# Value products of an attention stage in three split passes over 256 queries

### What is the reference?

```python
q, k, v = jnp.split(h @ w_in, [ATTN_HEADS * HEAD_DIM, (ATTN_HEADS + KV_HEADS) * HEAD_DIM], axis=-1)
q = rms_norm(q.reshape(b_, s_, ATTN_HEADS, HEAD_DIM), qn_g)      # k likewise, then both rotated
...
def block(qblk):                                                  # 128 queries
    sc = jnp.einsum('bqkgd,bskd->bkgqs', qblk, k).astype(jnp.float32) * scale
    pr = jax.nn.softmax(sc, axis=-1).astype(v.dtype)
    return jnp.einsum('bkgqs,bskd->bqkgd', pr, v)
...
return x + o @ w_out
```

### What was edited?

The steps of a head are ordered prompt 0 and 1, sample 0 and 1, prompt 2 and 3, in three items of 256 queries. ScalarE's copy of the transposed probabilities now makes a high part of type fp32r, and VectorE subtracts it from PSUM into a low part one slot later (`flip_low`); the values are split in the same way once per key/value head. The value products become `product3` over 256 queries. The bank of the transposes and the value products wait for the low part (`pT_lo`) where they waited for the copy (`pT_read`).

```diff
@@ -184,12 +184,11 @@
 
 STEPS, ITEMS, LAST_STEP = [], [], []
 for _h in range(AH):
-    for _s, _len in ((0, SEQ), (SEQ, DEC)):
-        for _q in range(_len // P):
-            STEPS.append((len(ITEMS), _h, _s, _len, _q))
-        ITEMS.append((_h, _s, _len))
+    for _s, _len, _q in ((0, SEQ, 0), (SEQ, DEC, 0), (0, SEQ, 2)):
+        STEPS += [(len(ITEMS), _h, _s, _len, _q), (len(ITEMS), _h, _s, _len, _q + 1)]
+        ITEMS.append((_h, _s, _len, _s + _q * P))
         LAST_STEP.append(len(STEPS) - 1)
-HEAD_STEPS = len(STEPS) // AH
+HEAD_STEPS, HEAD_ITEMS = len(STEPS) // AH, len(ITEMS) // AH
 
 
 
@@ -217,12 +216,15 @@
         for _r in range(HEAD_STEPS):
             _t = _j * HEAD_STEPS + _r
             _put(_at + 11 + _r + LAG, "flip", _t)
+            _put(_at + 12 + _r + LAG, "flip_low", _t)
             if _t in LAST_STEP:
                 _put(_at + 13 + _r + LAG, "values", LAST_STEP.index(_t))
                 _put(_at + 14 + _r + LAG, "result", LAST_STEP.index(_t))
 for _i, (_n, _kind, _j) in enumerate(QK):
     _at = 8 * (_n + 1)
     if _kind == "q":
+        if _j == AH // KVH - 1:
+            _put(_at + 11 + HEAD_STEPS, "values_split", 1)
         for _r in range(HEAD_STEPS):
             _put(_at + 11 + _r, "scores", _j * HEAD_STEPS + _r)
         for _r in range(HEAD_STEPS):
@@ -293,6 +295,7 @@
         middle = at("middle", [FG, 2, 2], fresh(FG * 4 * 4))
         negmax = at("negmax", [2, 2], fresh(32))
         expsum = at("expsum", [2, 2], fresh(32))
+        sample_lo_at = fresh(2 * 2 * P * 4)
         assert place[0] <= nc.sbuf_usable_end, (place[0], nc.sbuf_usable_end)
         ident, mask = tab[:, 0, :], tab[:, 1:3, :]
 
@@ -328,13 +331,18 @@
         wave = at("wave", [2, FG, TT, FW], A, F32R)
 
         kpair = at("kpair", [KVH, 2, TOK], Dreg, F32R)
-        v_c = at("v_c", [TT, KVH * HD], Dreg + 4 * KB3)
+        v_turned = at("v_turned", [TT, HD], Dreg + 5 * KB3)
+        v_hi = [at("v0_hi", [TT, HD], Dreg + 4 * KB3, F32R), at("v1_hi", [TT, HD], Dreg, F32R)]
+        v_lo = [at("v0_lo", [TT, HD], B + 14 * KB3, F32R), at("v1_lo", [TT, HD], Dreg + KB3, F32R)]
         v_flat = [T[5], sumsq]
         ropes = at("ropes", [2, TOK], Dreg + 6 * KB3)
         probs = [T[5], sumsq, upw]
         probs = [probs[0][:, 0:SEQ], probs[1][:, 0:SEQ], probs[2][:, :, :].rearrange("p a b -> p (a b)")]
-        probsT = [at("probs_t", [4, SEQ], Dreg + 8 * KB3),
-                  at("sample_t", [7, TOK], T_AT[5])[:, 0:7:6, SEQ:TOK]]
+        QW = 2 * P
+        probs_hi = [at("probs_hi", [4, QW], Dreg + 8 * KB3, F32R),
+                    at("sample_hi", [7, TOK], T_AT[5], F32R)[:, 0:7:6, SEQ:TOK]]
+        probs_lo = [at("probs_lo", [4, QW], Dreg + 8 * KB3 + 4 * QW * 4, F32R),
+                    at("sample_lo", [2, QW], sample_lo_at, F32R)]
 
         raw_more = at("w_raw_more", [2, KT, P], B + 2 * max(CHUNKS) * KB3)
         raws = [raw[:, 0, :, :], raw[:, 1, :, :], raw_more[:, 0, :, :], raw_more[:, 1, :, :]]
@@ -431,8 +439,9 @@
         qk_cos, qk_sum, qk_hi, qk_lo = sem("qk_cos"), sem("qk_sum"), sem("qk_hi"), sem("qk_lo")
         s_done, s_max, s_neg, s_exp, s_inv, s_norm = (sem("s_done"), sem("s_max"), sem("s_neg"), sem("s_exp"),
                                                       sem("s_inv"), sem("s_norm"))
-        pT_done, pT_read, pv_done, pv_hi, pv_lo = (sem("pT_done"), sem("pT_read"), sem("pv_done"), sem("pv_hi"),
-                                                   sem("pv_lo"))
+        pT_done, pT_hi, pT_lo, pv_done, pv_hi, pv_lo = (sem("pT_done"), sem("pT_hi"), sem("pT_lo"), sem("pv_done"),
+                                                        sem("pv_hi"), sem("pv_lo"))
+        v_halved, v_split = sem("v_halved"), sem("v_split")
         input_passed = sem("input_passed")
         y_turned, y_first, y_second = sem("y_turned"), sem("y_first"), sem("y_second")
         y_stored = sem("y_stored")
@@ -1025,7 +1034,7 @@
                 ln = STEPS[j][3]
                 pe.wait_ge(s_norm, j + 1)
                 if j >= 2:
-                    pe.wait_ge(pT_read, j - 1)
+                    pe.wait_ge(pT_lo, j - 1)
                 elif j == 1:
                     pe.wait_ge(vT_read, HEADS + KVH)
                 for m in range(ln // P):
@@ -1033,14 +1042,15 @@
                 last.then_inc(pT_done, 1)
 
             def values(a):
-                h, s0, ln = ITEMS[a]
-                kv = h // (AH // KVH)
-                pe.wait_ge(pT_read, LAST_STEP[a] + 1)
+                h, s0, ln, _ = ITEMS[a]
+                kv, sample = h // (AH // KVH), int(s0 > 0)
+                pe.wait_ge(v_split, kv + 1)
+                pe.wait_ge(pT_lo, LAST_STEP[a] + 1)
                 if a:
                     pe.wait_ge(pv_lo, a)
                 for m in range(ln // P):
-                    last = pe.matmul(values_bank[:, 0:ln], v_c[:, s0 // P + m, kv * HD:(kv + 1) * HD],
-                                     probsT[a % 2][:, m, 0:ln], start=m == 0, stop=m == ln // P - 1)
+                    last = product3(values_bank[:, 0:QW], v_hi[kv][:, s0 // P + m, :], v_lo[kv][:, s0 // P + m, :],
+                                    probs_hi[sample][:, m, :], probs_lo[sample][:, m, :], m == 0, m == ln // P - 1)
                 last.then_inc(pv_done, 1)
 
             def between(slot):
@@ -1059,6 +1069,7 @@
                         pe.wait_ge(unit_read, reads(BASE["c"] + slot // 8 - 1))
                         if i:
                             pe.wait_ge(vT_read, HEADS + i)
+                            pe.wait_ge(v_split, i)
                         for m in range(TT):
                             last = pe.transpose(unit_ps[:, 1, m // HT, (m % HT) * P:(m % HT + 1) * P],
                                                 v_flat[i][:, m * P:(m + 1) * P], ident)
@@ -1078,7 +1089,7 @@
                     moving = pairB if kind == "o" else pairA
                     for k in range(kt * (slot % 4) // 4, kt * (slot % 4 + 1) // 4):
                         if kind == "o":
-                            pe.wait_ge(pv_lo, 2 * (k + 1))
+                            pe.wait_ge(pv_lo, HEAD_ITEMS * (k + 1))
                         if j == 0:
                             pe.wait_ge(h_lo, KT + k + 1)
                         tokens = slice(half * HALF, (half + 1) * HALF)
@@ -1431,15 +1442,21 @@
             def flipped(j):
                 a, _, _, ln, qt = STEPS[j]
                 act.wait_ge(pT_done, j + 1)
-                if a >= 2:
-                    act.wait_ge(pv_done, a - 1)
-                act.activation(probsT[a % 2][:, 0:ln // P, qt * P:(qt + 1) * P],
-                               flip_bank(j)[:, 0:ln].rearrange("p (m q) -> p m q", q=P), ACT.Copy).then_inc(pT_read, 1)
+                earlier = a - (1, 3, 2)[a % HEAD_ITEMS]
+                if earlier >= 0:
+                    act.wait_ge(pv_done, earlier + 1)
+                act.activation(probs_hi[int(ln == DEC)][:, 0:ln // P, qt % 2 * P:(qt % 2 + 1) * P],
+                               flip_bank(j)[:, 0:ln].rearrange("p (m q) -> p m q", q=P), ACT.Copy).then_inc(pT_hi, 1)
+
+            def values_halved():
+
+                act.wait_ge(s_done, AH // KVH * HEAD_STEPS)
+                act.activation(v_hi[1][:, :, :], v_turned[:, :, :], ACT.Copy).then_inc(v_halved, 1)
 
             def result_hi(a):
-                h, s0, ln = ITEMS[a]
+                h, _, _, q0 = ITEMS[a]
                 act.wait_ge(pv_done, a + 1)
-                act.activation(pairB[:, h, 0, s0:s0 + ln], values_bank[:, 0:ln], ACT.Copy).then_inc(pv_hi, 1)
+                act.activation(pairB[:, h, 0, q0:q0 + QW], values_bank[:, 0:QW], ACT.Copy).then_inc(pv_hi, 1)
 
             def gained_ropes(kind, turn):
 
@@ -1470,7 +1487,9 @@
                     elif what == "values":
                         result_hi(i)
                     elif what == "values_turn":
-                        values_turned(HEADS + i + 1, unit_ps[:, 1, :, 0:HALF], v_c[:, :, i * HD:(i + 1) * HD])
+                        values_turned(HEADS + i + 1, unit_ps[:, 1, :, 0:HALF], (v_turned if i else v_hi[0])[:, :, :])
+                    elif what == "values_split":
+                        values_halved()
                 if slot - PREP_SLOT.get(slot // 8 - 1, 0) in range(8, 8 * len(C_UNITS) + 1, 8):
                     ahead(BASE["c"] + j)
             project("c_out", 1)
@@ -1991,10 +2010,31 @@
                                   ALU.mult).then_inc(s_norm, 1)
 
             def result_lo(a):
-                h, s0, ln = ITEMS[a]
+                h, _, _, q0 = ITEMS[a]
                 dve.wait_ge(pv_hi, a + 1)
-                dve.tensor_tensor(pairB[:, h, 1, s0:s0 + ln], values_bank[:, 0:ln],
-                                  pairB[:, h, 0, s0:s0 + ln].bitcast(F32), ALU.subtract).then_inc(pv_lo, 1)
+                dve.tensor_tensor(pairB[:, h, 1, q0:q0 + QW], values_bank[:, 0:QW],
+                                  pairB[:, h, 0, q0:q0 + QW].bitcast(F32), ALU.subtract).then_inc(pv_lo, 1)
+
```

(26 more changed lines are left out.)

### What does the profiler show before the change?

How to read it: one execution, slowest core, us unless ns; L and a number is a source line. 1 busy time by engine, 2 the same in 40 slices (tenths; PEclk the granted TensorE clock), 3 DMA queues, 4 the chain that set the end, 5 groups by cost and what they waited for, 6 DMA issues and landing times.

```text
span 1633.3 us, 23688 instructions
## 1 busy us (share of the span) xinstructions
PE 1594.1 (98%) x9384; PEld 1544.4 (95%) x9384; DVE 1046.8 (64%) x1620; ACT 662.2 (41%) x1068; POOL 81.1 (5%) x50
## 2 busy tenths in 40 slices
PE   6999899999999999999999999999999999999998
PEld 5999889989999999999999888798999999999998
DVE  5433665776775587477654666677677747756764
ACT  4532224453343244144332666555424414423431
POOL 3000100000000000000122221000000000000000
PEclk9999999999999999999999999999999999999999
DMA  4122002222222122212223211031231221221222
GB/s 139 52 65 53 26 26 66 60 70 62 69 76 78 58 72 85 71 52 72 84 69 91 56 41 39 12 91 53 65 89 54 84 71 52 72 84 52 78 78 77
DMA packets 197293, 108.11 MB, mean 66 GB/s; under 512 B 5536, under 2 KB 195104, under 8 KB 197184
## 3 DMA queue, kind: packets, MB, share of 16 engines
q1 hardware_dynamic: 195520, 104.61, 22.8%
q0 software_dynamic: 288, 1.57, 0.3%
q10 hardware_dynamic: 1376, 0.42, 0.1%
HBM read 99.51 MB, written 3.15 MB: 63 GB/s over the span
## 4 chain that ended last, share of the span: by engine, by line
PE 92%; DVE 4%; ACT 1%; issue 1%; DMA 1%; ACTq 0%; DVEq 0%
PE unit_ps L574 15%; PE unit_ps L576 14%; PE unit_ps L575 14%; PE unit_ps L875 13%; PE unit_ps L876 13%; PE unit_ps L877 13%; PE unit_ps L1042 2%; PE misc_ps L1009 1%; PE misc_ps L574 1%; PE misc_ps L576 1%; PE misc_ps L575 1%; PE unit_ps L769 1%; DMA w_raw<-in_ab_w_in 1%; DVE w_lo L1491 1%; DVE negmax L1979 1%
## 5 line engine op out<-in xcount | busy, mean ns | idle before, releaser
L875 PE MATMUL unit_ps<-h_pair,w_hi 128*128 128x384 f32 x1232 | 412.9, 335 | 6.8 <-ACT t L1350 4.4
L877 PE MATMUL unit_ps<-h_pair,w_lo 128*128 128x384 f32 x1232 | 411.6, 334 | 0.0
L876 PE MATMUL unit_ps<-h_pair,w_hi 128*128 128x384 f32 x1232 | 411.6, 334 | 0.0
L574 PE MATMUL unit_ps<-pair_b,w_hi 128*128 128x384 f32 x960 | 322.8, 336 | 7.2 <-DVE w_lo L1491 5.0
L576 PE MATMUL unit_ps<-pair_b,w_lo 128*128 128x384 f32 x960 | 320.9, 334 | 0.0
L575 PE MATMUL unit_ps<-pair_b,w_hi 128*128 128x384 f32 x960 | 320.8, 334 | 0.0
L875 PEld LDWEIGHTS unit_ps<-h_pair,w_hi 128*128 128x128 f32 x1232 | 231.2, 188 | 9.5 <-ACT t L1350 5.7
L876 PEld LDWEIGHTS unit_ps<-h_pair,w_hi 128*128 128x128 f32 x1232 | 231.3, 188 | 0.0
L877 PEld LDWEIGHTS unit_ps<-h_pair,w_lo 128*128 128x128 f32 x1232 | 231.2, 188 | 0.0
L574 PEld LDWEIGHTS unit_ps<-pair_b,w_hi 128*128 128x128 f32 x960 | 180.2, 188 | 9.4 <-DVE w_lo L1491 6.3
L1127 ACT ACTIVATE w_hi<-w_raw 128x1024 fp32r<-128x1024 f32 (+3 forms) x83 | 78.7, 948 | 255.3 <-PE unit_ps L576 193.2
(11 more groups left out here) (255 smaller groups left out, 2045.9 us busy)
## 6 DMA issues: line engine op xcount, KB each, us to landing
w_raw<-in_w_gate SPq DMA_DIRECT2D x22, 512.0 KB, 3.9
w_raw<-in_w_up SPq DMA_DIRECT2D x22, 512.0 KB, 5.2
w_raw_more<-in_w_gate SPq DMA_DIRECT2D x22, 512.0 KB, 3.9
w_raw_more<-in_w_up SPq DMA_DIRECT2D x22, 512.0 KB, 5.2
w_raw<-in_w_down SPq DMA_DIRECT2D x24, 384.0 KB, 3.5
w_raw_more<-in_w_down SPq DMA_DIRECT2D x24, 384.0 KB, 3.5
w_raw<-in_ab_w_in SPq DMA_DIRECT2D x16, 512.0 KB, 4.0
w_raw<-in_c_w_in SPq DMA_DIRECT2D x12, 512.0 KB, 3.9
```

The costliest lines, as they stand in the source:

```text
L574: pe.matmul(out, w_hi, m_hi, start=start, stop=False)
L875: pe.matmul(out, hi, m_hi, start=starts and k == 0, stop=False, skip_group_check=True)
L876: pe.matmul(out, hi, m_lo, start=False, stop=False, skip_group_check=True)
L877: last = pe.matmul(out, lo, m_hi, start=False, stop=k == HK - 1, skip_group_check=True)
```

### How fast was the old version?

| what | value |
|---|---|
| median of 3 runs (lowest to highest) | 1636.93 us (1633.57 to 1638.05) |
| the profiled execution's own time | 1636.16 us |
| its span in the trace | 1633.3 us |
| TensorE matmul busy | 1594.1 us (98%) |
| VectorE busy | 1046.8 us (64%) |
| ScalarE busy | 662.2 us (41%) |
| GpSimd busy | 81.1 us (5%) |
| granted TensorE clock, mean | 0.997 of full speed |
| value products, 512 queries (busy, records) | 28.9 us, 64 |
| value products, 256 queries (busy, records) | 8.4 us, 32 |

### What was predicted before the run?

The prediction took TensorE to bound the attention stage: -5 us of saved products and changeovers plus 3 us of stalls on VectorE made -2 us, so 1634.5 us, 8 in 10 between 1629 and 1642.

### Faster or slower?

About level: a run takes 0.33% more time than it did.

The changed kernel takes 1642.18 us (median of 9 runs, 1637.28 to 1642.87), the kernel before beside it 1636.25 us. The ratio is 1.0033, with a 95% interval of 1.0021 to 1.0045: slower, by 5 to 6 us.

A forecast was written before the change was run, and what follows sets the result against it.

The forecast's parts named there:

- The saving on TensorE: Attention stage: fp32r products replacing full-precision ones save 0.51 us per head, 4 us over eight heads, plus 1 us for changeovers.
- The price of the subtractions in VectorE's own time: Attention stage, VectorE: 48 subtractions out of PSUM, about 28 us in a 140 us stage.
- Most fit into gaps; I put the stalls of TensorE at 0.4 us per head, 3 us: Attention stage: most new VectorE subtractions fit its gaps, so TensorE stalls only 0.4 us per head, 3 us.
- the last three heads would suffer most: End of the attention stage: most of the 3 us of TensorE stalls fall in the last three heads.
- a busy share, 12.2 of 14 us: Late attention stretch: VectorE, busy 9.37 of 14 us, gets another 2.8 us, making 12.2 of 14.
- The way to the other side that the prediction named: Attention stage: nearly full VectorE holds each head back 1.5 us, 12 us in all, 1644 us; slower by over 0.3%: 0.25.

### Why was the prediction wrong?

The prediction was 1634.5 us with a range of 1629 to 1642; measured were 1642.18 us against 1636.25. The main cause of the slowdown is the new work on VectorE, the 48 subtractions that make the probabilities' low parts above all: with them left out the kernel took 1631.47 us, 0.31% under the kernel before, where the whole change, measured again, took 1642.42 us, 0.35% over it, some 11 us apart. TensorE did get its saving, and VectorE took more than that back.

- **The saving on TensorE** was put at 5 us: 4.11 us of float32 products per head against 30 products 0.12 us apart, and 1 us for changeovers. It is real and a little larger. With neither the subtractions nor the second key/value head's split, but with the same matmuls, the kernel took 1629.92 us, 6.5 us under the kernel before, and a steady head took 19.02 us in place of 19.75.
- **The price of the subtractions in VectorE's own time** was right: 28 us estimated, 28.4 measured.
- **The step that failed** is "Most fit into gaps; I put the stalls of TensorE at 0.4 us per head, 3 us": the subtractions were to cost TensorE 3 us of waiting. With the saving alone the attention stage takes 149.7 us, with the whole change 161.1: 11.4 us are lost, not 3, and 8.2 of them already with the subtractions alone (157.9). That the last three heads would suffer most was right: they lose 5.7 us. In whole kernels the sum is -6.5 + 12.5 = +6 us: 1636.43 us before, 1629.92 without the new work, 1642.42 with all of it.
- **Why they don't fit.** The estimate took a busy share, 12.2 of 14 us, for room. VectorE's idle time lies in front of operations whose inputs come from ScalarE: in one head it waited 2.09 us for a root and 0.76 us for a weight's high part, and then had seven operations in a row, of which the last step's subtraction is the last and the value product's release. TensorE stood 0.35 us there in a steady head and up to 1.5 us in the last three, where there is less projection work between two steps: in the head with the 1.5 us VectorE was busy for 16.1 of 17.95 us, in a steady one for 15.9 of 19.65. This reading is of the traces; no run moved a subtraction within VectorE's order and left the rest alone.
- **It is more than that one wait.** With all subtractions kept, but the value products no longer waiting for them, the time was 1638.37 us: 4.0 us of the 11. A steady head got back only 0.3 of the 0.6 us it loses. TensorE then waited for results to be read out of the value bank (3.9 us in the stage), for normalised probabilities (1.1) and for transpose banks (0.6). The other 7 us thus belong to the time that the subtractions take in VectorE's order and to the bank they hold until they are done. The short waits for banks point to the order as the larger part, but the two were not tried apart.
- **A cost that was not in the sum:** the second key/value head's values are split in the middle of the stage (0.84 us on ScalarE, 1.40 us on VectorE), which stalled TensorE once for 2.02 us, with the granted clock down to 0.57 behind it. Its own 1.40 us is not all: VectorE first waited 2.02 us for ScalarE's part, and one normalisation behind it took 1.86 us in place of 0.49 beside a GpSimd product. All five traces with this split have such a normalisation, the three without have none; that GpSimd is what holds it up was not tried. Without that split the kernel took 1638.68 us, 3.7 us less; when the subtractions are gone, the split costs only about 1.6 us, which is not clear of the noise. Both fill the same queue.
- **The way to the other side that the prediction named,** VectorE holding each head back until 12 us are lost, at 1644 us, is nearly what came in size, though not as 1.5 us in each head: steady heads lose 0.6 us, the head with the split 3.6, the last three 1.6 to 2.2.

One thing stays open. The profiled executions of the changed kernel were the fastest of their sets (1637.28 and 1638.13 us, mean clock 0.998 and 0.997), and most others took 1641 to 1645 us at 0.993 to 0.996. Their lower clock is recorded, but not where it fell. The stage explains 4.7 of the 5.9 us between the medians; the rest is in no trace.

### What carries over to other kernels?

An engine that is idle a third of the time need not have that third to give to work that another engine waits for (VectorE was busy for 105 of 156 us in the attention stage before, and 28 us more cost TensorE 8 to 11): look up what stands in front of the new operation in that engine's program order, and whether its idle time lies before or behind that place. When a saving on the bottleneck is paid for with work on a second engine, price the second engine by a run that leaves the new work out but keeps the matmuls, since the saving and the loss show apart only there. Taking one wait away can move the stall to the next operation that waits for the same queue, as it did here.

### What did the runs show of the hardware?

TensorE's granted clock can fall to half behind one stall of 2 us, in a stage that is otherwise dense. TensorE's timeline of the changed kernel, at the split of the second key/value head's values:

```profile
977.23 0.34 PE L585 MATMUL unit_ps<-pair_a,w_lo 128*128 128x384 f32 x1
979.59 0.36 PE L583 MATMUL unit_ps<-sample_hi,v_hi 128*128 128x256 f32 x1 [2.02 <-DVE sample_lo L2023]
979.78 0.29 PE L584 MATMUL unit_ps<-sample_lo,v_hi 128*128 128x256 f32 x1
979.90 0.39 PE L585 MATMUL unit_ps<-sample_hi,v_lo 128*128 128x256 f32 x1
980.08 0.42 PE L583 MATMUL unit_ps<-sample_hi,v_hi 128*128 128x256 f32 x1
980.30 0.42 PE L584 MATMUL unit_ps<-sample_lo,v_hi 128*128 128x256 f32 x1
980.51 0.41 PE L585 MATMUL unit_ps<-sample_hi,v_lo 128*128 128x256 f32 x1
```

And the window behind the stall (busy us by engine, then the clock):

```profile
979.60:983.60 4.00, 4.00 (x16) 3.71 (x17) 2.19 (x3) 1.77 (x3) 0.00 (x0) 0.57 0.33 97
```

The products start 0.21 us apart where they started 0.12 apart, which is the level of 1.2 GHz in place of 2.4. A mean of 0.57 shows that most of these 4 us ran at it. The run with results a slot later shows the same behind a stall of 2.07 us (0.55 over 953.5 to 957), and the stalls of 1.5 us and less in this stage left the clock at 1.00. But the length of a stall does not decide it. A stall of 2.04 us ahead of the attention stage, at 835 us, was followed by a clock of 0.57 in the kernel before (837.5 to 841.5) and of 1.00 in the changed kernel (836.6 to 840.6). With results a slot later, another stall of 2.07 us left it at 1.00 (1023.5 to 1027.5), while one of 1.68 us brought it to 0.54 (202.5 to 210) that left it at 1.00 in the changed kernel (201.7 to 209.7). And in seven of the eight traces it was low around 230 us, behind no stall of 0.7 us or more. So executions of one kernel can differ by where the clock falls, as the two traces of the changed kernel do in their first 20 us (1.00 and 0.91). The busy line hides this: TensorE is shown as fully busy while it does half the work.

A plain float32 product, too, costs what its records say only when their starts are taken: 8 records of 512 columns took 3.43 us, 0.43 us each, two for each matmul, where a 512-column fp32r product starts 0.23 us after the one before. Three split passes are thus a little cheaper than one float32 matmul at 512 columns (0.70 against 0.86 us); at 256 columns they are not (0.36 against 0.34 us, from the sample item's 4 records in 0.68 us). A head gains 0.7 us in all (19.02 against 19.75), of which the products themselves make 0.5.
